# Positions as two factors, a paired start of the input projection, and two PSUM banks for the scan's y products

### What does this kernel compute?

```python
def trunk_layer(x, mod, lp, init):                  # x: 128 prompt tokens, 256 sample tokens, 1024 wide
    sh1, sc1, gt1, sh2, sc2, gt2 = (mod[:, i] for i in range(N_MOD))    # silu(cond) @ w_ada + b_ada
    h = rmsnorm(x, lp['norm1_w']) * (1 + sc1) + sh1
    m, states = hybrid_mixer(h, lp, init)           # proj = h @ w_in; conv; SSD scan; delta-rule scan; w_out
    x = x + gt1 * m
    h = rmsnorm(x, lp['norm2_w']) * (1 + sc2) + sh2
    x = x + gt2 * hier_moe(h, lp)                   # 32 experts, 2 chosen per token
    return x, states
def grid_sincos_2d(n_tokens):                       # added to the sample tokens; 4 rows x 64 columns
...
    return jnp.concatenate([jnp.sin(ar), jnp.cos(ar), jnp.sin(ac), jnp.cos(ac)], axis=-1)
def ssd_chunked(x, dt, a_neg, bmat, cmat, h0):      # chunks of 128, forward and backward
...
    cb = jnp.einsum('bcign,bcjgn->bcijg', cmat, bmat)
    y_diag = jnp.einsum('bcijgh,bcjghp->bcighp', cb[..., None] * decay, xdt)
...
    y_off = jnp.einsum('bcign,bcghpn->bcighp', cmat, h_prev) * jnp.exp(acum)[..., None]
```

### What does the change do?

Positions come as `pos` (128 x 272: 4 x 4 row values, 4 x 64 column values for each partition) and are added by two broadcast adds, both when x is first loaded and when it is loaded again after the delta-rule scan. The third modulation load goes to `ada_c`, in the upper part of `mix`, instead of the first half of `ring_b`. The first projection load is made in two halves. ScalarE rounds blocks 0 and 1 ahead of h1, GpSimd makes their remainders without the wait for the whole of h1, and TensorE runs both blocks together, w_lo before h_lo. In the scan the y products alternate between banks 4 and 7; the second of these also holds scores, so the scores of a chunk are made later and the odd units wait for their masking. Several small tiles and semaphores are merged.

```diff
-        loads = ada(0, range(4), None) + \
+        loads = ada(0, (0, 1, ADA_C, 3), None) + \
...
+        Y_BANK = (4, 7)
...
-            sp.dma_start(k_t[:, :, 0:DEC_SEQ], pos_t.rearrange("(k p) t -> p k t", p=P)).then_inc(x_in, 16)
+            sp.dma_start(pos[:, :], pos_t).then_inc(x_in, 16)
+            first_half = lambda h: (slots[RING][:, :, 256 * h:256 * h + 256], wi[:, :, XBC0 + 256 * h:XBC0 + 256 * h + 256])
...
+                if i == LOAD_PROJ:
+                    sp.dma_start(*first_half(0)).then_inc(first_in, 16)
+                    sp.dma_start(*first_half(1)).then_inc(slot_in[RING], 16)
+                    return
...
-            pool.wait_ge(h1_full, KD)
             for n, (load, c, kind, i) in enumerate(blocks):
+                if n == 2:
+                    pool.wait_ge(h1_full, KD)
                 pool.wait_ge(hi_ready, n + 1)
...
-            def first_block():
-                pe.wait_ge(hi_ready, 1)
-                for x, (w, h, made) in enumerate(((0, h1_hi, h1_hi_ready), (0, h1_lo, h1_ready), (1, h1_hi, h1_hi_ready))):
+            def first_blocks():
+                pe.wait_ge(hi_ready, 2)
+                for x, (w, h, made) in enumerate(((0, h1_hi, h1_hi_ready), (1, h1_hi, h1_hi_ready), (0, h1_lo, h1_ready))):
                     if w:
-                        pe.wait_ge(split_ready, 1)
+                        pe.wait_ge(split_ready, 2)
                     for k in range(KD):
                         pe.wait_ge(made, k + 1)
-                        last = nc.tensor.matmul(ps[:, 2, 0:ROW], w_split[:, 0, w, k, :], h[:, k, :], start=(x == 0 and k == 0), stop=(x == 2 and k == KD - 1))
-                last.then_inc(block_mm, 1)
+                        for n in range(2):
+                            last = nc.tensor.matmul(ps[:, 2 + n, 0:ROW], w_split[:, n, w, k, :], h[:, k, :], start=(x == 0 and k == 0), stop=(x == 2 and k == KD - 1))
+                            if x == 2 and k == KD - 1:
+                                last.then_inc(block_mm, 1)
...
-                if u == 0:
-                    if t:
-                        pe.wait_ge(cb_ready, t)
-                    for g in range(2):
...
+            def scores(t):
+                if t:
+                    pe.wait_ge(cb_ready, t)
+                    pe.wait_ge(y_ready, 4 * t - 2)
+                for g in range(2):
...
-                if n:
-                    pe.wait_ge(y_ready, n)
+                if n > 1:
+                    pe.wait_ge(y_ready, n - 1)
+                if n % 2:
+                    pe.wait_ge(cb_ready, (n + 1) // 4 + 1 if n < len(SSD_UNITS) - 1 else TT)
+                y_at = lambda b, e: ps[64 * e:64 * e + 64, Y_BANK[n % 2], b * P:(b + 1) * P]
...
+                if n in (4, 8):
+                    scores(n // 4)
...
-            for k in range(KD):
-                if k == KD // 2:
-                    hi_part(0)
+            for n in range(2):
+                hi_part(n)
+            for k in range(KD):
...
-            V.tensor_tensor(x0_t[:, :, SEQ:TOK], x0_t[:, :, SEQ:TOK], k_t[:, :, 0:DEC_SEQ], ALU.add).then_inc(x_ready, 1)
+            add_positions().then_inc(x_ready, 1)
...
+            for n in range(len(SSD_UNITS)):
+                if n % 4 == 0:
+                    masked_scores(n // 4)
```

More of the change, by code:

```diff
@@ L30 @@
 CHUNK_COLS = 512
+GRID_W, GRID_R = 64, DEC_SEQ // 64
+POS_COLS = 4 * GRID_R + 4 * GRID_W
 XBC0 = SSD_WIDTH
@@ L71, in sem @@
             return ctx.enter_context(nc.semaphore(name))
-        RING = 4
+        RING, ADA_C = 4, 6
         CAP = 64
@@ L89, in hybrid_step @@
         with nc.sbuf_tensor("below_sel_a", [P, 4096], fp32), nc.sbuf_tensor("sel_a", [P, 5, TT, 2 * CAP], fp32r) as sel_a:
+            pass
+        with nc.sbuf_tensor("below_ada_c", [P, KD * CHUNK_COLS], fp32), nc.sbuf_tensor("ada_c", [P, KD, CHUNK_COLS], fp32) as ada_c:
             pass
@@ L110, in hybrid_step @@
         pg = sb("pg", [P, 6, 4, DN_HEADS])
[L111 to L114, removed]
+        o_ss = silu_c[:, :, :].rearrange("p k c -> p (k c)")[:, 0:TT * DN_HEADS].rearrange("p (t h) -> p t h", t=TT)
+        o_rs = o_ss
+        pos = sb("pos", [P, POS_COLS])
+        pos_r, pos_c = pos[:, 0:16].rearrange("p (k r) -> p k r", k=4), pos[:, 16:POS_COLS].rearrange("p (k c) -> p k c", k=4)
+        qk_norm = sb("qk_norm", [P, 4, TT, DN_HEADS])
+        q_n2, k_n2, v_scale, o_eps = [qk_norm[:, i, :, :] for i in range(4)]
         cums = sb("cums", [P, TT, P])
@@ L187, in hybrid_step @@
         pc_in = sem("pc_in")
+        first_in = sem("w_first_half_in")
         x_in = sem("x_in")
@@ L190, in hybrid_step @@
         wab_in = sem("wab_in")
-        h0_in = sem("h0_in")
-        s0_in = sem("s0_in")
+        states_in = sem("states_in")
         w_in_sem = [sem(f"w_ready{i}") for i in range(RING)]
@@ L195, in hybrid_step @@
         act_step = sem("act_step")
-        silu_zero = sem("silu_zero")
         silu_ready = sem("silu_ready")
@@ L311, in hybrid_step @@
         sg = carve(7168, 6, TT, 48)
+        k_inv = sg[:, 5, :, 0:DN_HEADS]
         sq = carve(1792, 4, TOK)
@@ L331, in hybrid_step @@
         mix_flat = mix[:, :, :].rearrange("p k t -> p (k t)")
-        slots = [r[:, i, :, :] for r in (ring_a, ring_b) for i in range(2)] + [m[:, 0:KD * 512].rearrange("p (k n) -> p k n", k=KD) for m in (mix_flat, kv_flat)]
+        slots = [r[:, i, :, :] for r in (ring_a, ring_b) for i in range(2)] + [m[:, 0:KD * 512].rearrange("p (k n) -> p k n", k=KD) for m in (mix_flat, kv_flat)] + [ada_c]
         down = [m.rearrange("p k n -> p (k n)").rearrange("p (f n) -> p f n", f=FK) for m in slots]
         down_in = [[sem(f"down{e}_lo_in"), sem(f"down{e}_hi_in")] for e in range(2)]
-        slot_in = w_in_sem + [sem("w_ready4")]
+        slot_in = w_in_sem + [sem("w_ready4"), None, sem("ada_c_in")]
         n_loads = [slot_of.count(s) for s in range(6)]
@@ L384, in hybrid_step @@
         rest_dve = sem("rest_dve")
-        router_in = sem("router_in")
         rows_selected = sem("rows_selected")
@@ L400, in hybrid_step @@
         gexp_ready = sem("gexp_ready")
-        rank_mm = sem("rank_mm")
         sel_ready = sem("sel_ready")
@@ L404, in hybrid_step @@
         slots_ready = sem("slots_ready")
-        rows_mm = sem("rows_mm")
-        rows_ready = sem("rows_ready")
         cur_ready = sem("cur_ready")
@@ L588, in _ @@
             for d in range(2):
-                pool.dma_start(h_st[:, 2 * d, :], h0_ssd[d]).then_inc(h0_in, 16)
+                pool.dma_start(h_st[:, 2 * d, :], h0_ssd[d]).then_inc(states_in, 16)
             for j in range(NJ):
@@ L605, in _ @@
             pool.wait_ge(ssd_m_ready, len(SSD_UNITS))
-            pool.dma_start(router_sb, router).then_inc(router_in, 16)
+            pool.dma_start(router_sb, router).then_inc(states_in, 16)
             def inverse_step(j, n):
@@ L622, in _ @@
             for d in range(2):
-                pool.dma_start(dn_s[:, 1, d, :], s0_dn[d, :, :, :].rearrange("k h v -> k (h v)")).then_inc(s0_in, 16)
+                pool.dma_start(dn_s[:, 1, d, :], s0_dn[d, :, :, :].rearrange("k h v -> k (h v)")).then_inc(states_in, 16)
             for j in range(NJ):
@@ L694, in _ @@
             last.then_inc(stat_ready, 1)
-            pe.wait_ge(silu_ready, 1)
+            pe.wait_ge(silu_ready, 2)
             ada_products(0, 0, range(KD))
@@ L711, in turn_sums @@
                 last.then_inc(qk_turned, 1)
-            def first_block():
-                pe.wait_ge(hi_ready, 1)
-                for x, (w, h, made) in enumerate(((0, h1_hi, h1_hi_ready), (0, h1_lo, h1_ready), (1, h1_hi, h1_hi_ready))):
+            def first_blocks():
+                pe.wait_ge(hi_ready, 2)
+                for x, (w, h, made) in enumerate(((0, h1_hi, h1_hi_ready), (1, h1_hi, h1_hi_ready), (0, h1_lo, h1_ready))):
                     if w:
-                        pe.wait_ge(split_ready, 1)
+                        pe.wait_ge(split_ready, 2)
                     for k in range(KD):
                         pe.wait_ge(made, k + 1)
-                        last = nc.tensor.matmul(ps[:, 2, 0:ROW], w_split[:, 0, w, k, :], h[:, k, :], start=(x == 0 and k == 0), stop=(x == 2 and k == KD - 1))
-                last.then_inc(block_mm, 1)
-            first_block()
-            for n, (load, c, kind, i) in list(enumerate(blocks))[1:]:
+                        for n in range(2):
+                            last = nc.tensor.matmul(ps[:, 2 + n, 0:ROW], w_split[:, n, w, k, :], h[:, k, :], start=(x == 0 and k == 0), stop=(x == 2 and k == KD - 1))
+                            if x == 2 and k == KD - 1:
+                                last.then_inc(block_mm, 1)
+            first_blocks()
+            for n, (load, c, kind, i) in list(enumerate(blocks))[2:]:
                 pe.wait_ge(split_ready, n + 1)
@@ L793, in seg_products @@
                     pe.wait_ge(dec_ready, n - 1)
-                if u == 0:
-                    if t:
-                        pe.wait_ge(cb_ready, t)
```

(84 more changed lines are left out.)

1 line of the change is left out of this document (removed).

### Where does the old version spend its time?

The page is one execution under the profiler, slowest core; times in us unless marked ns, Lnnn a source line. Parts: engine busy times, 40 slices in busy tenths (PEclk is TensorE's granted clock), DMA queues, the critical chain, the costliest instruction groups (busy, mean ns, idle before and its releaser), DMA issues.

```text
span 1169.7 us, 21559 instructions
## 1 busy us (share of the span) xinstructions
PE 1037.3 (89%) x9055; PEld 679.7 (58%) x9055; DVE 514.2 (44%) x1013; ACT 293.9 (25%) x663; POOL 228.9 (20%) x180
## 2 busy tenths in 40 slices
PE   2799999998898788888999799998988989999895
PEld 1599999997554577778555454443433433444342
DVE  0675776213874455667410433442332333333344
ACT  2432333434452334344100330110111111111112
POOL 0554555561141322322000200000000000000000
PEclk9899999999996999999999899999998999999998
DMA  9742423416052600100412589999999999999993
GB/s 358 255 144 73 144 97 120 144 73 243 10 207 87 253 4 4 40 3 22 144 46 99 214 307 387 407 425 427 425 426 426 424 426 426 426 425 425 426 426 126
DMA packets 54909, 279.11 MB, mean 239 GB/s; under 512 B 6712, under 2 KB 14136, under 8 KB 36016
## 3 DMA queue, kind: packets, MB, share of 16 engines
q1 hardware_dynamic: 51296, 270.12, 57.4%
q0 software_dynamic: 3536, 7.85, 1.8%
HBM read 278.12 MB, written 4.72 MB: 242 GB/s over the span
## 4 chain that ended last, share of the span: by engine, by line
PE 60%; DMA 23%; DVE 10%; ACT 3%; issue 2%; POOL 1%; SPq 1%; DVEq 0%; ACTq 0%
DMA ring_b<-in_w_up 18%; PE ps L734 18%; PE ps L1173 13%; PE ps L1003 7%; DMA ring_a<-in_w_gate 4%; PE ps L1191 2%; PE ps L675 2%; DVE temp L1793 1%; PE ps L824 1%; DMA kv<-in_pos_t 1%; PE ps L926 1%; PE ps L952 1%; PE ps L979 1%; PE ps L804 1%; PE ps L833 1%
## 5 line engine op out<-in xcount | busy, mean ns | idle before, releaser
L734 PE MATMUL ps<-h_hi,w_split 128*128 128x392 f32 x784 | 204.3, 342 | 0.6 <-POOL w_split L584 0.6
L1173 PE MATMUL ps<-ring_b,temp 128*64 128x512 f32 x512 | 124.3, 642 | 28.9 <-DMA ring_b<-in_w_up 28.9
L734 PEld LDWEIGHTS ps<-h_hi,w_split 128*128 128x128 f32 x784 | 143.6, 188 | 3.5 <-issue 2.5
L734 PE MATMUL ps<-h_lo,w_split 128*128 128x392 f32 x392 | 134.2, 342 | 0.0
L584 POOL TENSOR_TENSOR w_split<-ring_a,w_split 128x1024 fp32r<-128x1024 f32 x46 | 114.5, 2489 | 92.3 <-ACT w_split L1309 92.3
L1173 PE MATMUL ps<-ring_a,temp 128*64 128x512 f32 x512 | 114.6, 599 | 7.8 <-DMA ring_a<-in_w_gate 6.9
L1191 PE MATMUL ps<-mix,temp 128*64 128x512 f32 x256 | 112.9, 594 | 2.5 <-issue 0.7
L1191 PE MATMUL ps<-kv,temp 128*64 128x512 f32 x256 | 113.3, 596 | 0.0
L2020 DVE SCALAR_TENSOR_TENSOR temp<-temp,silu_c,ps 128x512 f32<-128x512 f32 x16 | 12.0, 747 | 227.5 <-PE ps L1173 227.5
L1173 PEld LDWEIGHTS ps<-ring_b,temp 128*64 128x64 f32 x512 | 43.7, 147 | 107.9 <-issue 107.9
L1173 PEld LDWEIGHTS ps<-ring_a,temp 128*64 128x64 f32 x512 | 42.6, 139 | 76.7 <-issue 76.5
(11 more groups left out here) (329 smaller groups left out, 1652.3 us busy)
## 6 DMA issues: line engine op xcount, KB each, us to landing
ring_b<-in_w_up SPq DMA_DIRECT2D x30, 2048.0 KB, 18.1
ring_a<-in_w_gate SPq DMA_DIRECT2D x28, 2048.0 KB, 17.3
mix<-in_w_down SPq DMA_DIRECT2D x32, 1024.0 KB, 16.4
kv<-in_w_down SPq DMA_DIRECT2D x32, 1024.0 KB, 18.5
ring_a<-in_w_in SPq DMA_DIRECT2D x11, 2048.0 KB, 7.7
ring_a<-in_w_ada SPq DMA_DIRECT2D x6, 2048.0 KB, 11.4
ring_b<-in_w_ada SPq DMA_DIRECT2D x6, 2048.0 KB, 19.1
ring_a<-in_w_gate SPq DMA_DIRECT2D x16, 512.0 KB, 6.9
```

Source lines behind the costliest of these rows:

```text
L734: last = nc.tensor.matmul(ps[:, 2 + n % 3, 0:ROW], w[:, k, :], h[:, k, :], start=(k == 0 and x == 0), stop=(k == KD - 1 and x == 2))
L1173: last = nc.tensor.matmul(ps[64 * e:64 * e + 64, 2 + n, :], xg_t[:, k, 64 * e:64 * e + 64], slots[2 * n + e][:, k, :], start=(k == 0), sto ...
```

### How long did it take before?

| | before |
|---|---|
| median of 3 runs | 1172.71 us |
| the profiled execution | 1171.63 us |
| its span | 1169.7 us |
| granted TensorE clock, mean (1 is full) | 0.961 |
| TensorE / VectorE / ScalarE / GpSimd busy | 89% / 44% / 25% / 20% |
| chain: TensorE / DMA / VectorE | 60% / 23% / 10% |
| chain: DMA of the up weights of the experts | 18% |

### Did it help?

New time over old: 0.9949, so faster.

| | kernel before | changed kernel |
|---|---|---|
| median, 14 runs each | 1173.01 us | 1168.11 us |
| lowest to highest | 1168.2 to 1178.77 | 1163.98 to 1170.32 |
| the profiled execution, its span | 1171.63, 1169.7 us | 1165.01, 1163.2 us |
| mean granted clock of the profiled execution | 0.961 | 0.957 |

The ratio is 0.9949, 95% interval 0.9933 to 0.9964. Of 1173 us that is 6.0 us, between 4.2 and 7.9.

The account below looks back on a forecast made before the run. Bound where the change acts by a chain, not one engine. Start and first blocks 6 plus scan 3.5 make 9.5 us, 8.5 kept for overlap or shrinkage: 1164.2 us, 8 times in 10 between 1159 and 1170.

Parts of the forecast that it names:

- The light position load: At the start: 0.91 MB less ahead of the modulation weights at 402 GB/s, so modulation is ready about 2.2 us sooner.
- The paired blocks: First projection blocks: remainders made while h1 is built, both blocks end near 49, 6 us sooner, load's 2.2 included.
- a collision that the prediction named as a risk: First projection blocks: GpSimd and VectorE hold each other up, leaving only 1 to 2 us of the gain.
- its way to the other side: GpSimd's early remainders take VectorE's memory path, TensorE's clock falls in the wait, start's and scan's gains undone: 1175 us.
- The scan: Scan: TensorE's 9.3 us of waits for VectorE's output step come back only in part, giving 3.5 us.
- VectorE's idle time of 2.58 us: Scan: of the long wait, what comes back is VectorE's own idle time before the next decay unit, 2.58 us.
- the new waits for the scores: Scan: the new waits for the scores fall behind work already done; no separate size given.
- one wait for a busy VectorE: Scan: TensorE waits once 4.4 us for VectorE's output step, with VectorE itself full around that wait.
- The stream of expert weights: Later part: the expert weights' stream starts when the output projection is reached and so moves with it; no size given.

Follow-up runs that it names:

- five traces with two banks: Changed kernel traced twice, with the load put back, with GpSimd's remainders late, and with loads holding back the start; scans took 88.1 to 90.8 us.
- all eight traces: Kernel before and changed kernel, two traces each, and changed kernel with load put back, one bank, late remainders or held start; 776.2 to 783.3 us from the delta-rule scan on.
- the second set: Changed kernel, unchanged, timed again beside the kernel before, 12 runs against 23: 1167.66 against 1173.13 us, ratio 0.9955 (0.9929 to 0.9982).

### Why was the prediction right, and where it was off?

The prediction was 1164.2 us, between 1159 and 1170, faster by over half a per cent with a chance of 0.7. The median was 1168.11, the ratio 0.9949: the right direction and inside the range, but 6.0 us of gain where 8.5 were forecast.

**The main cause** of the gain is a shorter start and a scan that waits less, each shown by undoing it. With a load of 0.92 MB put back alone, the modulation of h1 (the input of the projection) starts 2.7 to 3.3 us later. With GpSimd's early remainders taken back alone, the projection ends at 272.96 us, and not 267.4 to 267.8 (272.9 before the change). With one PSUM bank for the y products the scan is 94.9 us, and not 88.1 to 90.8 (92.7 and 93.5 before). Together the two traces of the changed kernel start the delta-rule scan at 383.49 and 387.09 us, the two before at 393.49 and 394.29: on the mean 8.6 us sooner. The whole kernel bears out two of the three: beside the kernel before, the changed one has 0.9949 and 0.9955, with one bank 0.9984 (1172.39 us), with GpSimd's remainders late 0.9987 (1173.23 us), both level with the kernel before within their intervals. With the load put back it has 0.9954 (1170.59 us), so the load's share is shown at the start alone. The first projection load in two halves, the new order of the three products and the merged semaphores were not undone alone.

**The light position load, forecast 2.2 us.** It gave about 3: h1 starts at 34.79 and 34.15 us in the two traces of the changed kernel, at 37.94 and 36.94 before. The term was 0.91 MB at 402 GB/s, the rate between 20 and 40 us, which is 2.26 us and rounds to 2.3. Ahead of the add, which starts at 14.13, the queue is slower: in the kernel before it moved 369 and 380 GB/s from 8 to 12 us, at which 0.91 MB take 2.4 to 2.5 us, an estimate. The rest is open; the start of h1 differs by 0.6 to 1.0 us between two traces of one kernel.

**The paired blocks, forecast 6 us with the load's share and both blocks done near 49.** They were done at 50.5, 4.9 us sooner than before; at the projection's end it was 4.9 to 5.5. The mechanism was right: with GpSimd's early remainders taken back nothing of it is left at the projection's end (272.96 us, although h1 starts at 34.88). The size was off by two things that the runs don't separate. One is a collision that the prediction named as a risk, but only as a whole, with 1 to 2 us left, or not at all. A VectorE step of h1 lasted up to 2.46 us, about the length of a GpSimd remainder, and h1 took 8.81 us in place of 4.72; with the early remainders taken back it took 4.73. It cost the chain less than these 4.1 us, because TensorE started its products behind the first four of the sixteen steps and the remainders were already done. The other is the clock, at 0.50 from about 37 to 44 us: the 46 products of the two blocks took 9.83 us, and 10.90 in the second trace, where the pace of the next 192 (34.29 us) gives 8.2. The prediction counted a fall of the clock only in its way to the other side, 1175 us.

The Trainium skill, "SBUF — State Buffer", section "SBUF: two separate sides", states that VectorE and GpSimd share a pair of ports as an exclusive lock, held for the whole instruction by whoever starts first, where VectorE's instruction has two SBUF inputs or runs in a two-port mode. The trace agrees on the lock: the longest step is 2,455 ns and the remainder 2,350 ns, and the median step (402 ns) has about the old length (373). The steps of h1 have one tensor input; in which mode they ran no view shows.

**The scan, forecast 3.5 us.** It was 4.6 in the first pair of traces; over all five traces with two banks its mean length is 89.7 us against 93.1 before, 3.4. That this meets the forecast is in part luck. The forecast counted on VectorE's idle time of 2.58 us behind the long wait coming back, and on "the new waits for the scores fall behind work already done". Both held in two of the five traces (idle time 0.51 and 0.46 us, waits of 1.1 and 1.0). In the three others both failed: the odd unit's y products waited 4.7 us for the masked scores, because the second bank also holds scores, and the idle time was 3.3 to 3.4 us. What the prediction took for one wait for a busy VectorE, 4.4 us, was a collision with GpSimd in the kernel before already: VectorE's output product took 2.50 us there, behind a GpSimd product that had started 0.12 us sooner, and 0.42 elsewhere. The second bank took away the wait for that product but not the collision. The masking of the scores stands behind the same product in VectorE's queue, so a wait of 4.7 us took the place of the one of 4.4. Where the collision stays, the scan is 90.5 to 90.8 us, 1.9 to 3.0 less than before: the second bank gives 4.1 to 4.4 (against the 94.9 with one bank) and the new order of the scores costs 1.4 to 2.2. Where it is missed, the scan is 88.1.

**The stream of expert weights, forecast to move with the rest.** This held. With 4.1 MB of loads put ahead of the modulation weights, h1 started 11.5 to 12.1 us later and the kernel ended 13.4 later. Nothing behind the start absorbs a shift.

**Why 6.0 us at the end and not the 8.6 at the delta-rule scan.** The first pair of traces suggests a loss of 4.2 us in the experts, of which 3 go with a longer stretch of low clock. A second trace of the unchanged kernel had that stretch too, and 489.0 us where the first had 485.0; the changed kernel has 489.2 and 488.4. So that loss is scatter, and the 485.0 the odd one out. Over all eight traces the part from the delta-rule scan on, the same work in all but the add of the positions, lasted 776.2 to 783.3 us, in no order that goes with the change. Between runs the time follows the mean granted clock: in 25 runs of the kernel before, with clocks of 0.951 to 0.965 and times of 1168.95 to 1182.15 us, it falls 0.87 us for each 0.001 (correlation -0.87). In the second set the changed kernel ran at 0.9577 on the mean of 12 runs and the one before at 0.9589 on that of 23, which at that slope is 1 us of the missing 2.6. The runs of one kernel spread over 0.006 and 0.017, so this difference can be chance; whether the denser start costs clock is open. The rest is within the intervals, which reach 7.9 and 8.3 us. That the gain passed half a per cent is not clear: 0.51% in the first set, 0.45% in the second.

### What carries over to other kernels?

A step moved off the critical chain can collide with the chain on the way: look in the line view for a maximum that has the length of another engine's instruction. When a wait is long once and short elsewhere, look at what the engine waited for was doing: here a product of 0.42 us took 2.50 because GpSimd had started first. A second buffer does not remove that. When it is a bank that also serves something else, follow the wait for that other use down to the engine queue in which it stands: here it stood behind the same product, and a wait of 4.4 us became one of 4.7. And before the difference of two traces is explained, take a second trace of the same kernel: here one stage differed by 4 us between two executions of the same code.

### What was not expected of the hardware?

- Which of VectorE and GpSimd started first decided the length of a VectorE instruction (0.42 or 2.42 us) and 2.3 to 2.7 us of the scan; one kernel shows both. In all eight traces GpSimd was ahead where the y products of the unit before ran at the full clock (1.07 to 1.09 us), and behind where they ran at 0.50 (1.99 us): the two scans with the slower products were the shortest of all.
- VectorE's step with a single tensor input (tensor and two per-partition scalars) collided as the two-input steps do: 2,455 ns against 373.
- The granted clock fell to 0.50 at the same points of the program in nearly all traces (the h1 stage, the scan's first third, the end of the scan, the router), but the stretch in the first expert pairs lasted from 4 to 10 us, and one kernel spread over 13 us on one chip.
